# Weight pieces in the expert rows' ring, values first, and host-laid x and keys: the prologue of a two-layer decoder kernel

**Profile.** One profiled execution on the slowest core, in us unless ns is written; L12 is line 12 of the kernel. 1 busy time (PEld: TensorE's weight loads), 2 busy tenths in 40 slices (PEclk: granted clock), 3 DMA queues, 4 the chain that ended last, 5 costly groups with the idle time before them and its releaser, 6 DMA issues.

```text
span 1827.7 us, 19244 instructions
## 1 busy us (share of the span) xinstructions
PE 1594.1 (87%) x6172; PEld 914.5 (50%) x6172; DVE 1201.0 (66%) x3236; ACT 291.3 (16%) x916; POOL 584.2 (32%) x516
## 2 busy tenths in 40 slices
PE   8999789988978899899978889899898787878786
PEld 4595435656543444466734444457664343434332
DVE  2114686765677786657676787756667778777765
ACT  1101121110112111111111211211111111111111
POOL 0000233333244443322224433232223443444441
PEclk9999899999998999999989999999998998899989
DMA  8787999999999999999999999999999999999995
GB/s 325 250 287 245 419 422 421 421 421 420 421 410 421 421 413 422 421 419 420 421 416 397 402 410 422 422 421 421 420 421 400 401 406 392 421 421 418 421 404 240
DMA packets 100805, 726.27 MB, mean 397 GB/s; under 512 B 11168, under 2 KB 11872, under 8 KB 12512
## 3 DMA queue, kind: packets, MB, share of 16 engines
q0 software_dynamic: 73728, 536.90, 71.3%
q1 hardware_dynamic: 26608, 186.92, 25.8%
q10 hardware_dynamic: 368, 1.22, 0.2%
HBM read 723.95 MB, written 1.05 MB: 397 GB/s over the span
## 4 chain that ended last, share of the span: by engine, by line
DMA 54%; PE 24%; DVE 13%; issue 4%; ACT 2%; DVEq 1%; POOL 1%; POOLq 0%
DMA uv_sb<-in_peer_uv,ints 54%; PE banks L598 11%; PE banks L393 7%; DVE uv_sb L1063 6%; PE banks L404 3%; DVE banks L1096 2%; PE banks L564 1%; DVEq L810 1%; ACT diag_sb L758 1%; ACT small L748 1%; POOL uv_sb L364 1%; DVE small L1084 1%; DVE small L1079 1%; DVE small L1076 1%; PE banks L384 1%
## 5 line engine op out<-in xcount | busy, mean ns | idle before, releaser
L598 PE MATMUL banks<-uv_sb,diag_sb 128*128 128x512 f32 x1788 | 864.0, 638 | 202.6 <-ACT diag_sb L758 202.5
L364 POOL DMA_INDIRECT uv_sb<-in_peer_uv,ints x512 | 584.0, 1141 | 1215.0 <-PE banks L598 585.7
L1063 DVE CUSTOM_DVE_ANT_0 uv_sb<-uv_sb,x_sb 128x1024 f32<-128x1024 f32 x512 | 613.8, 1223 | 324.3 <-DMA uv_sb<-in_peer_uv,ints 313.0
L598 PEld LDWEIGHTS banks<-uv_sb,diag_sb 128*128 128x128 f32 x1788 | 356.5, 204 | 663.7 <-issue 419.2
L393 PE MATMUL banks<-w_ring,xT_sb 128*128 128x512 f32 x576 | 256.6, 599 | 1.8 <-ACT xT_sb L633 1.4
L748 ACT ACTIVATE small<-small 128x4 f32<-128x4 f32 (+2 forms) x131 | 27.0, 206 | 1169.0 <-DVE small L1079 1169.0
L393 PEld LDWEIGHTS banks<-w_ring,xT_sb 128*128 128x128 f32 x576 | 108.4, 192 | 130.1 <-issue 127.4
L758 ACT ACTIVATE diag_sb<-const_sb,small 128x128 f32<-128x128 f32 x447 | 144.9, 391 | 30.2 <-DVE small L1084 29.7
L564 PEld LDWEIGHTS banks<-x1T_sb,w_ring 128*128 128x128 f32 x1024 | 118.9, 192 | 13.4 <-issue 12.4
L564 PE MATMUL banks<-x1T_sb,w_ring 128*128 128x128 f32 x1024 | 119.6, 275 | 0.7 <-ACT x1T_sb L633 0.7
L404 PEld LDWEIGHTS banks<-xT_sb,w_ring 128*128 128x128 f32 x1024 | 115.9, 192 | 1.6 <-issue 1.4
(11 more groups left out here) (122 smaller groups left out, 912.6 us busy)
## 6 DMA issues: line engine op xcount, KB each, us to landing
w_ring<-in_w SPq DMA_DIRECT2D x176, 1024.0 KB, 9.6
uv_sb<-in_peer_uv,ints POOLq DMA_INDIRECT x512, 18.6
const_sb<-in_consts ACTq DMA_DIRECT2D x1, 1096.0 KB, 9.8
x_sb<-in_x SPq DMA_DIRECT2D x2, 512.0 KB, 5.3
out<-x_sb SPq DMA_DIRECT2D x1, 512.0 KB, 12.0
out<-x_sb SPq DMA_DIRECT2D x2, 256.0 KB, 2.1
keys_sb<-in_peer_sub_keys SPq DMA_DIRECT2D x2, 128.0 KB, 10.6
const_sb<-in_consts ACTq DMA_DIRECT2D x1, 64.0 KB, 4.1
```

The costliest lines, as they stand in the source:

```text
L364: pool.indirect_dma_start(uv_rows[:, n % UV_RING, :], None, uv_flat, bass.IndirectOffsetOnAxis(ap=idx[h % 3][:, j:j + 1], axis=0)).then_in ...
L598: last = pe.matmul(acc[:, hf, :], diags[:, ROW_NO[n] % DIAGS, :], uv_rows[:, n % UV_RING, D + hf * BLK:D + (hf + 1) * BLK], start=False, s ...
L1063: dve.tensor_tensor_reduce(out=row, in0=row, in1=xs[:, head // PH % NT, :], scale=1.0, scalar=0.0, op0=ALU.mult, op1=ALU.add, accum_out=hd ...
```

**Timings so far.**

| what | value |
|---|---|
| time, median of 3 runs | 1830.21 us (1829.48 to 1830.58) |
| profiled execution: its time, its span | 1829.53 us, 1827.7 us |
| TensorE matmul (PE) busy | 1594.1 us, 87% |
| VectorE (DVE) busy | 1201.0 us, 66% |
| ScalarE (ACT) busy | 291.3 us, 16% |
| DMA moved | 726.27 MB, mean 397 GB/s |
| of it expert rows | 536.90 MB |

**Computes.**

```python
for l in range(2):
    mix = token_mixer(x, ...)            # q,k,v of two branches, gates: x @ w_in (1024 x 6656)
    x = layer_norm(alpha * x + mix)      # branches: attention (8 heads of 64), retention (4 heads)
    q = (x @ w_query)                    # PEER: 8 heads, 2 x 128 each
    s = einsum(q, sub_keys)              # 128 scores per half; top 16 of each half,
    idx = top16(pairs of the two)        # then the best 16 of the 256 pairs
    h = gelu(dot(x, expert_u[idx]))      # one row of u and one of v per token, head and k
    x = layer_norm(alpha * x + sum(softmax * h * expert_v[idx]))
```

**Patch.** Seven of the eleven row slots also take weight pieces until tile 1's k_a piece (`LENT_END`); the pieces go round eleven places till then, and round the four of `w_ring` after. GpSimd gathers into slots 0 to 3 at once and into slots 4 to 10 once TensorE has read the piece that lies there. In the mixer the three value units come first (steps 2 to 4), and the attention's scores, exponents and transposes of a tile are each done in one step. The host hands over x and the keys in transposed layout as well: x_T of tiles 0 and 1 goes straight to `xT`, so their eight transposes and copies are gone (tiles 2 and 3 keep them), and the keys go straight to `key_T`. Tile 0's norm rows for the first norm are broadcast by DMA, and not by matmuls and copies. The prologue now holds five steps of tile 1, and the slots of stage 0 hold one less. On ScalarE the query and score copies of a slot come ahead of the mixer step.

```diff
-MIX_PIECES = {2: (("q_a", 0), ("q_a", 1)), 3: (("k_a", 0), ("k_a", 1)), 4: (("q_r", 0), ("q_r", 1)),
-              5: (("k_r", 0), ("k_r", 1)), 7: (("v_a", 0), ("v_a", 1)), 8: (("v_r0", 0), ("v_r0", 1)),
-              10: (("v_r1", 0), ("v_r1", 1)), 11: (("g_r0", 0), ("g_r0", 1)), 12: (("g_r1", 0), ("g_r1", 1)),
+MIX_PIECES = {2: (("v_a", 0), ("v_a", 1)), 3: (("v_r0", 0), ("v_r0", 1)), 4: (("v_r1", 0), ("v_r1", 1)),
+              5: (("q_a", 0), ("q_a", 1)), 6: (("k_a", 0), ("k_a", 1)), 7: (("q_r", 0), ("q_r", 1)),
+              8: (("k_r", 0), ("k_r", 1)), 10: (("g_r0", 0), ("g_r0", 1)), 12: (("g_r1", 0), ("g_r1", 1)),
...
-    return {0: 5, **{1 + i * 21 // 16: 6 + i for i in range(17)}}.get(slot)
+    return {0: 6, **{1 + i * 21 // 15: 7 + i for i in range(16)}}.get(slot)
...
+
+LENT = 4
+LENT_END = PIECE_NO[(1, "k_a", 1)] + 1
+
+
+PLACES = [(n - LENT_END) % (UV_RING if n < LENT_END else W_RING) for n in range(len(PIECES))]
+BEFORE = [max((m for m in range(n) if PLACES[m] == PLACES[n]), default=None) for n in range(len(PIECES))]
+
+
...
+        def piece_read(engine, n):
+
+            fill, halves = piece_end(n)
+            if fill is None:
+                engine.wait_ge(half_used, halves)
+            else:
+                wait_full(engine, fill)
+
+        def place_of(n):
+            if PLACES[n] < W_RING:
+                return w_ring[:, PLACES[n] * PIECE:(PLACES[n] + 1) * PIECE]
+            return uv_rows[:, PLACES[n], :]
+
...
         def _(sp):
-            sp.dma_start(xs[:, 0, :], x[0, 0:P, :]).then_inc(x_in[0], 16)
+            sp.dma_start(xT_sb[:, 0:BLK], x_T[0, :, 0:BLK]).then_inc(xT_in[0], 16)
             for n, (tile, unit, half) in enumerate(PIECES):
-                if n >= W_RING:
-                    fill, halves = piece_end(n - W_RING)
-                    if fill is None:
-                        sp.wait_ge(half_used, halves)
-                    else:
-                        wait_full(sp, fill)
-                sp.dma_start(w_ring[:, n % W_RING * PIECE:(n % W_RING + 1) * PIECE],
-                             w[tile // NT, PIECE_ROWS.index((unit, half))]).then_inc(w_in[n % W_RING], 16)
-                if n == W_RING:
-                    sp.dma_start(xs[:, 1, :], x[0, P:SEQ, :]).then_inc(x_in[1], 16)
-                if (unit, half) == ("gate_r0", 0) and tile % NT == 0:
-                    sp.dma_start(keys, peer_sub_keys[tile // NT].rearrange("q k d -> k q d")).then_inc(keys_in, 16)
+                if BEFORE[n] is not None:
+                    piece_read(sp, BEFORE[n])
+                sp.dma_start(place_of(n), w[tile // NT, PIECE_ROWS.index((unit, half))]).then_inc(w_in[PLACES[n]], 16)
             sp.wait_ge(ln2_done, TILES - 1)
...
                         pool.sem_inc(order, 1)
+                    elif n >= LENT:
+                        piece_read(pool, LENT_END - UV_RING + n)
+                        pool.sem_inc(order, 1)
                     pool.indirect_dma_start(uv_rows[:, n % UV_RING, :], None, uv_flat,
...
                 keep = (t + 1) * P
+                if i >= NT:
+                    pe.wait_ge(ln2_done, i - NT + 1)
+                    for g in range(2):
+                        transposes([xs[:, t, (4 * g + c) * P:(4 * g + c + 1) * P] for c in range(4)], (i, f"xT{g}"))
+                yield
                 if i < NT:
-                    pe.wait_ge(x_in[t], 16)
+                    for in_half in xT_in:
+                        pe.wait_ge(in_half, 16 * (i + 1))
                 else:
-                    pe.wait_ge(ln2_done, i - NT + 1)
-                for g in range(2):
-                    transposes([xs[:, t, (4 * g + c) * P:(4 * g + c + 1) * P] for c in range(4)], (i, f"xT{g}"))
-                yield
-                wait_used(pe, (i, "xT1"))
+                    wait_used(pe, (i, "xT1"))
+                by_rows(i, "v_a", xT)
+                yield
+                by_rows(i, "v_r0", xT)
+                yield
+                by_rows(i, "v_r1", xT)
+                yield
                 by_rows(i, "q_a", xT)
...
                     last.then_inc(full((i, f"sc{kt}")), 1)
-                by_rows(i, "v_r0", xT)
+                by_rows(i, "g_r0", xT)
                 yield
                 pe.wait_ge(exp_ready, (i + 1) * MH)
-
-                def moba_transposes(g):
-                    p = pg_sb[:, 0:MH * keep].rearrange("p (h k) -> p h k", h=MH)
-                    per = 4 // (t + 1)
+                p = pg_sb[:, 0:MH * keep].rearrange("p (h k) -> p h k", h=MH)
+                per = 4 // (t + 1)
+                for g in range(2 * (t + 1)):
                     transposes([p[:, g * per + c // (t + 1), c % (t + 1) * P:(c % (t + 1) + 1) * P]
                                 for c in range(4)], (i, f"pT{g}"))
-
-                moba_transposes(0)
-                moba_transposes(1)
-                yield
-                if t == 1:
-                    moba_transposes(2)
-                    moba_transposes(3)
-                by_rows(i, "v_r1", xT)
-                yield
-                by_rows(i, "g_r0", xT)
-                yield
-                wait_used(pe, (i, "v_r1"))
+                yield
+                wait_used(pe, (i, f"pT{2 * t + 1}"))
                 bank = start((i, "ya"))
...
                     by_columns(i, "ret1", half, (i, "br_r1"), yrT)
-                pe.wait_ge(norms_in, 16)
-                norm_row(i, "n1g", i // NT)
...
-                norm_row(i, "n1b", i // NT)
+                if i:
+                    pe.wait_ge(norms_in, 16)
+                    norm_row(i, "n1g", i // NT)
...
+                if i:
+                    norm_row(i, "n1b", i // NT)
                 wait_used(pe, (i, "br_r1"))
...
                 by_rows(i, "mix1", mergedT)
-                if t == 0:
-                    pe.wait_ge(keys_in, 16 * (i // NT + 1))
-                    transposes([keys[:, q, :] for q in range(2)], (i, "keys"))
                 yield
...
+            def first_norm(i, name):
+                if i:
+                    norm_row(i, name)
+                else:
+                    n = "gb".index(name[-1])
+                    row = norms[KD * n:KD * (n + 1), :].rearrange("a b -> (a b)")
+                    act.dma_start(lnp[:, n, :], row.partition_broadcast(P)).then_inc(lnp_in, 16)
+
+            def load_keys(layer):
+                act.dma_start(key_sb[:, :], keys_T[layer]).then_inc(keys_in, 16)
+
...
-                for g in range(2):
-                    copy(xT[:, 4 * g:4 * g + 4, :], four(wait_full(act, (i, f"xT{g}"))), (i, f"xT{g}"))
+                if i >= NT:
+                    for g in range(2):
+                        copy(xT[:, 4 * g:4 * g + 4, :], four(wait_full(act, (i, f"xT{g}"))), (i, f"xT{g}"))
+                yield
+                copy(va[:, t, :], wait_full(act, (i, "v_a")), (i, "v_a"))
+                yield
+                copy(vr[:, t, 0:BLK], wait_full(act, (i, "v_r0")), (i, "v_r0"))
+                yield
+                copy(vr[:, t, BLK:D], wait_full(act, (i, "v_r1")), (i, "v_r1"))
...
+                for h in range(MH):
+                    act.activation(p[:, h, :], p[:, h, :], ACT.Exp, bias=negmax[:, h:h + 1],
+                                   accum_out=rsum[:, h:h + 1]).then_inc(exp_ready, 1)
+
+                def half_gate(hf):
+                    act.activation(gr[hf], wait_full(act, (i, f"g_r{hf}")), ACT.Tanh,
+                                   scale=0.5).then_inc(th_ready, 1)
+
+                half_gate(0)
+                yield
+                for g in range(2 * (t + 1)):
...
+                yield
+                half_gate(1)
+                yield
...
                 gate(3, "gate_r1")
+                if i == 0:
+                    for hf in range(2):
+                        at = slice(hf * BLK, (hf + 1) * BLK)
+                        act.dma_start(xT_sb[:, at], x_T[1, :, at]).then_inc(xT_in[hf], 16)
                 for g in range(2):
...
                 wait_used(act, (i, "br_a1"))
-                norm_row(i, "n1g")
+                first_norm(i, "n1g")
                 yield
                 wait_used(act, (i, "br_r1"))
-                norm_row(i, "n1b")
-                yield
-                if t == 0:
-                    copy(key_T, wait_full(act, (i, "keys"))[:, 0:2 * NKEY].rearrange("p (q k) -> p q k", q=2),
-                         (i, "keys"))
+                first_norm(i, "n1b")
+                yield
                 yield
...
             act.dma_start(const_sb[:, P:], consts[:, P:]).then_inc(tables_in, 16)
+            act.dma_start(xs[:, 0, :], x[0, 0:P, :]).then_inc(x_in[0], 16)
             act.dma_start(norms_sb[:, :], norms).then_inc(norms_in, 16)
+            load_keys(0)
+            act.dma_start(xs[:, 1, :], x[0, P:SEQ, :]).then_inc(x_in[1], 16)
             for step in range(2, 22):
...
                 next(first)
-            next(mix)
-            next(mix)
+            for step in range(1, 5):
+                next(mix)
```

(109 more changed lines are left out.)

**Estimate beforehand.** TensorE was taken to bound the prologue and transfers at 417 GB/s the rest. An earlier first gather (6 us) plus seven pieces ahead (17.6) less DMA gaps (3) gave 20.6 us, so 1809.5 us, range 1799 to 1819.

**After the run.** Change in run time: -0.97%.

The changed kernel takes 1812.16 us (median; 1809.81 to 1813.08) against 1829.85 us before: ratio 0.9903, interval 0.9891 to 0.9915, so 17.7 us faster. The profiled execution took 1813.08 us with a span of 1811.3 us.

What follows compares the result with a forecast made beforehand.

Steps and rivals of the forecast that it cites:

- What bounds the kernel: Whole kernel: TensorE sets the time until the first gather, about 175 us; from then on the transfers at 417 GB/s.
- Seven pieces ahead, 17.6 us: At the first gather: eleven weight pieces lie ahead of TensorE, not four; seven are 7.3 MB, 17.6 us at 417 GB/s.
- The prologue shorter by 6 us: TensorE's prologue before the first gather: less work there brings that gather about 6 us earlier.
- x by layout: Start of the prologue: the first projection, at 7.6 us, need not wait for transposes and copies; 1.5 us off.
- The keys' and tile 1's x transposes: TensorE's prologue: these transposes leave it, with the wait for their copy; about 1.8 us saved.
- The norm rows: TensorE's prologue: tile 0's norm rows leave it; 3.8 us saved.
- The new wait for the probabilities: Prologue: the probabilities are now used right after their transposes, a new wait put at 1 us.
- The give-back of 3 us: After the first gather: row slots 4 to 10 come free only as TensorE reads lent pieces; 3 us of DMA gaps.
- the strongest way to the other side: Three mixer stages: regrouped steps stall the row stream over 8 us each, ending near 1836 us; slower by over 0.2%: 0.03.
- Later stages at nothing: Mixer steps of later stages: their new order costs nothing, since TensorE has slack there.

**Why the prediction was right, and which of its terms were off.**

The main cause of the 17.7 us: seven more weight pieces are under way or loaded when the first gather goes out (53 issued by 178 us, against 46 in the same kernel without the lent slots). With everything of the change but the lent slots the kernel took 1827.50 us, 2.4 us under the old one; three lent slots brought it to 1819.94, seven to 1812.16.

**What bounds the kernel** (TensorE in the prologue, the transfers after it) was right. After the change the stretches from 300 us on still move 414 to 418 GB/s, and each kernel's bytes moved in the first 300 us, at 417 GB/s, give its time within 2.5 us. The Trainium skill, Perfetto Trace Analysis, Roofline, puts a single core's ceiling at about 435 GB/s, that of its 16 DMA engines. The traces agree, with slices that stop at 422 GB/s in every kernel.

**Seven pieces ahead, 17.6 us,** was right. At 200 us the changed kernel is 9.9 MB ahead; 2.1 MB of that are bytes that it moves more, and 7.8 MB are 18.7 us at 417 GB/s. The first gather, 1.45 us earlier, has 1.45 of them, and 17.2 are left for the pieces. That the 2.1 MB cost nothing fits, since they moved while the prologue's rate was 332 GB/s, but no run takes them away alone.

**The prologue shorter by 6 us** was the step that failed: the first gather came 1.45 us earlier. A fall of TensorE's clock, which the forecast had left out, took 3.3 us, and the norm rows brought 1.5 us less than their price. The parts, from the two traces:

- x by layout was to bring 1.5 us at the start. The first projection began at 7.45 us against 7.61, because the identity, issued behind half of the transposed x and amid the weights, landed at 7.4 us and not at 4.9. Yet the first projections had fewer slow records, 1.7 us over full rate (6.87 us a unit) in five units against 3.2 in two, and the 1.5 us came back there. The Trainium skill, DMA: Bandwidth & Descriptors, Issuing engines are not separate DMA queues, says that DMAs started from different engines run on the same 16 DMA engines and interleave. The traces agree: the 1.1 MB of tables took 9.8 and 9.9 us to land, before and after, while weights flowed.
- The keys' and tile 1's x transposes were priced at 1.8 us, and brought it: from the end of mix1 to the transposes of the normed tile 7.1 us pass (153.15 to 160.24), and 9.0 before (152.59 to 161.55).
- The norm rows were priced at 3.8 us. With them made by matmuls again TensorE spends 3.77 us where the changed kernel waits 1.53 us for VectorE's merge: 2.2 us.
- The new wait for the probabilities was put at 1 us and is 0.8 us: TensorE goes from the g_r0 projection to the use of the probabilities in 1.65 us, of which 0.87 are transposes that the old kernel has as well.
- I had priced no fall of the clock: TensorE's granted clock was 0.54 from 62 to 69 us, and the score matmuls and the g_r0 projection (half of retention's gate) there took 12.9 us. In the run with three lent slots the same instructions had full clock and took 9.6 us. So 3.3 us were lost.

The wait in the trace (in brackets, TensorE's idle time and what ended it):

```profile
73.78 1.04 PE L399 MATMUL banks<-const_sb,pg_sb 128*128 128x128 f32 x8
75.60 2.00 PE L502 MATMUL banks<-kv_sb,rm_sb 128*128 128x64 f32 x16 [0.79 <-ACT rm_sb L634]
```

Together: 1.7 us at the start, 1.9 of transposes, 2.2 of norm rows, less 0.8 and 3.3, are 1.7 us, against 1.45 measured.

**The give-back of 3 us** had the right size and the wrong place. I put it into gathers waiting for lent slots. They do wait, 15 us in sum, but pieces and rows keep the DMA at 394 GB/s or more from 190 to 250 us, and the lead shrinks by only 0.4 MB from 200 to 220 us. Returning the slots five pieces earlier took the waits away and cost 8 us. The give-back comes between 250 and 300 us, where the lead falls by 1.2 MB, 2.9 us at 417 GB/s. There VectorE has four score banks to mask and one reduction of 2.3 us in the slot, TensorE waits 5.2 us for diagonals, then runs below full clock, and row slots come free late: GpSimd waits 6.4 us for one, and the rate is 324 GB/s from 260 to 270 us.

```profile
257.63 4.64 PE L600 MATMUL banks<-uv_sb,diag_sb 128*128 128x512 f32 x5 [5.17 <-ACT diag_sb L765]
262.23 1.36 POOL L379 DMA_INDIRECT uv_sb<-in_peer_uv,ints  x1 [6.41 <-PE banks L600]
```

This is the mechanism that I gave as the strongest way to the other side, that regrouped steps stall the row stream, at 3 us and in one stage. (That way was priced at over 8 us in each of three stages; three times 8 us on 1809.5 are 1833.5 us, and the 1836 us named took a little more.) But the slot alone doesn't stop the transfers. The kernel with three lent slots has the same masks and the same reduction there, and longer waits:

```profile
260.40 2.08 PE L600 MATMUL banks<-uv_sb,diag_sb 128*128 128x512 f32 x2 [6.87 <-ACT diag_sb L765]
264.99 1.36 POOL L379 DMA_INDIRECT uv_sb<-in_peer_uv,ints  x1 [8.70 <-PE banks L600]
```

Still it moved 421 GB/s, as did both kernels with the lending in the old order (420 and 422). The gather that it issued just before the wait took 18.8 us to land, and the one of the changed kernel 11.1 us, so it had more rows still under way. Nor does that kernel keep what it saved: from 500 to 520 us it moved 344 GB/s, as did the one without lent slots (344) and about as the one with slots given back early (339), against 383 in the changed kernel, 384 and 385 with the lending in the old order, and 392 before. So the new grouping cost about 1 MB in each kernel that has it, at 260 us where all the pieces lie ahead and at 500 us where fewer do; part of it is made up later. Which instruction of the slot is to blame wasn't tried.

**Later stages at nothing** was nearly right: the lead grows from 8.4 MB at 300 us to 9.2 at 1700, some 2 us, whose cause stays open.

So 20.6 us were forecast (1809.5 us), and 17.7 came (1812.16 us). Whether the parts add up hangs on a small load. The lending alone in the old order, with the tables issued in time, gave 14.3 us, and the rest alone 2.4, together 16.7. But left as the code issues the tables, the lending alone gave 9.6, since they went out at 14.8 us and TensorE waited 3.3 us for the first rope (the rotation of q and k that needs the tables). With the values first that rope comes at 36.8 us, and the same late tables (out at 19.5 us) cost nothing.

**What to carry to other kernels.**

When a kernel has a compute-bound prologue and a transfer-bound rest, count the bytes that are in when the transfers become continuous: every empty buffer of the later phase can hold weights until then, and each megabyte ahead is worth its transfer time. Lend it up to the last piece before it is needed, since giving buffers back early left the DMA idle and cost 8 us here. A deeper lead doesn't hide a later stall: here the kernel with all pieces ahead had fewer rows under way when its row slots came free late, and its rate fell to 324 GB/s. Work taken off the engine that bounds the prologue pays only down to the next chain beside it, so price what then ends last. When a deeper prefetch goes in, look at small loads on other queues, tables above all: they now share the DMA engines with it, and a semaphore that stood for "the first piece" may stand for another.

**What the runs showed of the hardware.**

TensorE's granted clock fell to its lower level (0.50 of full speed, 1.2 GHz against 2.4) from 62 to 68 us in the changed kernel. Ahead of it TensorE had waited 2.3 us for a rotation on VectorE, and then done transposes and score matmuls of 128 columns; it was busy throughout the fall. The kernel with three lent slots passes the same instructions 1.8 us later at full clock, and the old kernel waits as long at 39 us and keeps 1.00. All the other kernels show the fall behind this wait, each in its one trace: the one without lent slots, the one with slots given back early and the one with norm rows by matmul took 11.2 us from the scores to the end of g_r0, 1.6 us over full clock, and in the two with the lending in the old order the scores and the projection behind them, at 41 and 44 us, took 1.6 us more than in the old kernel.

The stretch of 62 to 69 us, first of the changed kernel:

```profile
62.00:69.00 7.00, 7.00 (x24) 4.67 (x21) 3.29 (x4) 3.19 (x16) 0.00 (x0) 0.54 1.01 422
```

and of the run with three lent slots:

```profile
62.00:69.00 7.00, 6.75 (x37) 4.55 (x38) 3.30 (x5) 2.93 (x14) 0.00 (x0) 1.00 0.29 122
```

The granted clock is third from the end. The same chain, score matmuls to the end of g_r0, took 12.9 us in the one and 9.6 in the other. So the fall cost between nothing and 3.3 us, as much as whole terms of the prediction. What sets it off can't be told from these runs; a forecast for a prologue bound by TensorE should leave some us for it. The Trainium skill, TensorE: Matmul & The Clock Gate, Part 1, says that a clock gate has just two levels and that how busy TensorE has been recently chooses between them. The two levels are seen here (0.50 and 1.00 in stretches of 2 us).
